# Attention heads taken in pairs on TensorE, with VectorE and ScalarE reordered by pairs, in a hybrid decoder block

### Which function is being tuned?

```python
def forgetting_attention(q, k, v, log_f):
    S = q.shape[2]
    cum = jnp.cumsum(log_f, axis=-1)
    ...
    for i in range(S // Q_BLOCK):            # Q_BLOCK = 128
        q0, q1 = i * Q_BLOCK, (i + 1) * Q_BLOCK
        s = jnp.einsum('bhqd,bhkd->bhqk', q[:, :, q0:q1], k[:, :, :q1],
                       preferred_element_type=jnp.float32) * scale
        s = s + cum[:, :, q0:q1, None] - cum[:, :, None, :q1]
        causal = (q0 + jnp.arange(Q_BLOCK))[:, None] >= jnp.arange(q1)[None, :]
        p = jax.nn.softmax(jnp.where(causal, s, neg), axis=-1)
        outs.append(jnp.einsum('bhqk,bhkd->bhqd', p.astype(v.dtype), v[:, :, :q1]))
    return jnp.concatenate(outs, axis=2)
```

### What does the change do?

- TensorE makes the scores of two heads in one go, and alternates between them: each matmul of the even head (partitions 0 to 63) is followed by the same one of the odd head (64 to 127). The scores have four banks (0, 1, 3, 5) in place of two, and are made one pair ahead.
- The values of a pair are made together too, alternating between array columns 0 to 63 and 64 to 127.
- The transposes have one bank in place of two. Between the parts of a pair stand four half units of the projection: scores of the next pair, half, transposes, half, transposes, half, values, half.
- VectorE takes three taps before the first maxima, then goes by pairs: the maxima of the next pair, a tap, the copy of the first transposes, a tap, the scaling of the next pair's first head, a tap, the second copy, the scaling of the next pair's second head, four taps, the output. The taps are the same ones in the same order.
- ScalarE takes the exponentials of the next pair between the copies of gate units, all of them before the first sigmoid of the gates.

```diff
-        S_B, PT_B, O_B, M_B = [0, 1], [2, 3], 4, [6, 7]
+        S_B, PT_B, O_B, M_B = [0, 1, 3, 5], 2, 4, [6, 7]
...
-            for h in range(HEADS):
+            def head_exp(h):
                 a.wait_ge(max_done, 2 * h + 2)
                 if h >= 2:
                     a.wait_ge(pT_done, h - 1)
...
-                if h >= 1:
-                    gate_out(h - 1)
-                if h == 6:
+            head_exp(0)
+            head_exp(1)
+            for h in range(0, HEADS, 2):
+                gate_out(h)
+                if h + 2 < HEADS:
+                    head_exp(h + 2)
+                    head_exp(h + 3)
+                    gate_out(h + 1)
+                if h == 4:
                     a.wait_ge(unit_out_act, 14)
                     a.activation(gates[:, 0:KD, :], gates[:, 0:KD, :], ACT.Sigmoid).then_inc(gates_ready, 1)
             gate_out(HEADS - 1)
...
-            for step in range(HEADS + 1):
-                if step < HEADS:
-                    head_max(step)
-                taps(1)
-                if step >= 1:
-                    head_norm(step - 1)
-                    head_pT(step - 1)
-                taps(2)
-                if step >= 2:
-                    head_out(step - 2)
-            head_out(HEADS - 1)
+            taps(3)
+            for h in (0, 1):
+                head_max(h)
+            for h in (0, 1):
+                head_norm(h)
+            for h in range(0, HEADS, 2):
+                more = h + 2 < HEADS
+                if more:
+                    head_max(h + 2)
+                    head_max(h + 3)
+                taps(1)
+                head_pT(h)
+                if more:
+                    taps(1)
+                    head_norm(h + 2)
+                taps(1)
+                head_pT(h + 1)
+                if more:
+                    head_norm(h + 3)
+                    taps(4)
+                else:
+                    taps(TAPS)
+                head_out(h + 1)
...
-            def scores(h):
-                b, base, j = bank[S_B[h % 2]], 64 * (h % 2), h // 2
-                if h >= 2:
-                    pe.wait_ge(exp_done, h - 1)
+            def scores(p):
+                heads = (2 * p, 2 * p + 1)
+                if p >= 2:
+                    pe.wait_ge(exp_done, 2 * p - 2)
                 for q, o, keys in ((0, 0, PART), (1, PART, SEQ)):
                     qs = slice(q * PART, (q + 1) * PART)
-                    mm(b[:, o:o + keys], qk[base:base + HD, j, qs], qk[base:base + HD, KC + j, 0:keys], start=True, stop=False)
-                    mm(b[:, o:o + keys], AU[base:base + 40, j, qs], BU[base:base + 40, j, 0:keys], start=False, stop=False)
-                    ins = mm(b[:, o + keys - PART:o + keys], ident_b[:, :], causal[:, :], start=False, stop=True)
-                ins.then_inc(s_done, 1)
+                    for h in heads:
+                        base = 64 * (h % 2)
+                        mm(bank[S_B[h % 4]][:, o:o + keys], qk[base:base + HD, p, qs], qk[base:base + HD, KC + p, 0:keys],
+                           start=True, stop=False)
+                    for h in heads:
+                        base = 64 * (h % 2)
+                        mm(bank[S_B[h % 4]][:, o:o + keys], AU[base:base + 40, p, qs], BU[base:base + 40, p, 0:keys],
+                           start=False, stop=False)
+                    for h in heads:
+                        ins = mm(bank[S_B[h % 4]][:, o + keys - PART:o + keys], ident_b[:, :], causal[:, :], start=False, stop=True)
+                        if q == 1:
+                            ins.then_inc(s_done, 1)
...
-            def values(h):
-                base, j = 64 * (h % 2), h // 2
-                pe.wait_ge(pT_out, h + 1)
-                if h % 2 == 0 and h >= 2:
-                    pe.wait_ge(o_out, j)
+            def values(p):
                 b = bank[O_B]
...
+                pe.wait_ge(pT_out, 2 * p + 2)
+                if p >= 1:
+                    pe.wait_ge(o_out, p)
+                for c, pc, t, first in ((0, 0, 0, True), (PART, PART, 0, True), (PART, SEQ, 1, False)):
+                    for h in (2 * p, 2 * p + 1):
+                        base = 64 * (h % 2)
+                        ins = mm(b[base:base + HD, c:c + PART], v_sb[:, t, h * HD:(h + 1) * HD], probT[:, h % 2, pc:pc + PART],
+                                 start=first, stop=(c == 0 or not first))
+                ins.then_inc(o_done, 2)
...
-            for h in range(HEADS):
-
-                if h + 1 < HEADS:
-                    scores(h + 1)
-                project_in(10 + h, (1,))
-                transposes(h)
-                if h + 1 < HEADS:
-                    arrived(UNIT_PIECE[11 + h])
...
-                    project_in(11 + h, (0,))
...
+            for p in range(HEADS // 2):
+                if p == 0:
+                    pe.wait_ge(ada2_out, 8)
+                if p + 1 < HEADS // 2:
+                    scores(p + 1)
+                gate_half(4 * p + 1)
+                transposes(2 * p)
+                gate_half(4 * p + 2)
+                transposes(2 * p + 1)
+                gate_half(4 * p + 3)
+                if p + 1 < HEADS // 2:
+                    values(p)
+                    gate_half(4 * p + 4)
                 else:
...
-                values(h)
+                    values(p)
```

More of the change, by code:

```diff
@@ L554, in _ @@
                     a.wait_ge(pT_done, h - 1)
[L555 to L560, removed]
-                if h >= 1:
-                    gate_out(h - 1)
-                if h == 6:
+                ps, o = bank[S_B[h % 4]], 6 if h % 2 == 0 else 10
+                a.activation(prob[:, h % 2, 0:PART], ps[:, 0:PART], ACT.Exp, bias=st2[:, o:o + 1],
+                             accum_out=st2[:, o + 2:o + 3])
+                a.activation(prob[:, h % 2, PART:3 * PART], ps[:, PART:3 * PART], ACT.Exp, bias=st2[:, o + 1:o + 2],
+                             accum_out=st2[:, o + 3:o + 4]).then_inc(exp_done, 1)
+            head_exp(0)
[7 more added lines that the diff above has]
+                if h == 4:
                     a.wait_ge(unit_out_act, 14)
@@ L814, in head_max @@
             def head_max(h):
-                ps = bank[S_B[h % 2]]
+                ps = bank[S_B[h % 4]]
                 v.wait_ge(s_done, h + 1)
@@ L832, in head_pT @@
                     v.wait_ge(o_done, h - 1)
-                v.tensor_copy(probT[:, h % 2, :], bank[PT_B[h % 2]][:, 0:3 * PART]).then_inc(pT_out, 1)
+                v.tensor_copy(probT[:, h % 2, :], bank[PT_B][:, 0:3 * PART]).then_inc(pT_out, 1)
             def head_out(h):
@@ L1198, in transposes @@
             def transposes(h):
                 pe.wait_ge(p_ready, h + 1)
-                if h >= 2:
-                    pe.wait_ge(pT_out, h - 1)
+                if h >= 1:
+                    pe.wait_ge(pT_out, h)
                 for i in range(3):
                     o = i * PART
-                    ins = tr(bank[PT_B[h % 2]][:, o:o + PART], prob[:, h % 2, o:o + PART], ident[:, :])
+                    ins = tr(bank[PT_B][:, o:o + PART], prob[:, h % 2, o:o + PART], ident[:, :])
                 ins.then_inc(pT_done, 1)
-            def values(h):
-                base, j = 64 * (h % 2), h // 2
-                pe.wait_ge(pT_out, h + 1)
-                if h % 2 == 0 and h >= 2:
-                    pe.wait_ge(o_out, j)
-                b = bank[O_B]
[L1213 to L1216, removed]
@@ L1222, in _, with gate_half @@
             pe.wait_ge(ada2_out, 6)
+            pe.wait_ge(ada2_out, 7)
             scores(0)
-            for h in range(HEADS):
-                if h + 1 < HEADS:
-                    scores(h + 1)
-                project_in(10 + h, (1,))
-                transposes(h)
-                if h + 1 < HEADS:
-                    arrived(UNIT_PIECE[11 + h])
[L1232 to L1235, removed]
-                    project_in(11 + h, (0,))
+            def gate_half(i):
+                u = 10 + i // 2
+                if i % 2 == 0:
+                    arrived(UNIT_PIECE[u])
+                    if u >= 12:
+                        pe.wait_ge(unit_out_act, 8 + u - 11)
+                project_in(u, (i % 2,))
+            for p in range(HEADS // 2):
[11 more added lines that the diff above has]
+                    gate_half(4 * p + 4)
                 else:
```

### What did one profiled run look like?

The page is one execution under the profiler, slowest core; times in us unless marked ns, Lnnn a source line. Parts: engine busy times, 40 slices in busy tenths (PEclk is TensorE's granted clock), DMA queues, the critical chain, the costliest instruction groups (busy, mean ns, idle before and its releaser), DMA issues.

```text
span 745.8 us, 10017 instructions
## 1 busy us (share of the span) xinstructions
PE 678.8 (91%) x3371; PEld 385.4 (52%) x3371; DVE 303.6 (41%) x690; ACT 168.3 (23%) x294; POOL 33.2 (4%) x61
## 2 busy tenths in 40 slices
PE   2899999899999999998999989899899998899895
PEld 0488866677878458664344334344333343344343
DVE  2247988756644258452222322231222222212314
ACT  2010133111441032122213213121221132213211
POOL 7001111000000001000000000000000000000001
PEclk9779999999999999999999999999999999999997
DMA  8997989433331000745699999999999999999971
GB/s 304 386 387 252 390 309 342 188 113 114 112 141 57 0 3 18 322 169 199 267 431 426 424 424 431 421 427 431 423 426 431 422 430 424 424 431 421 426 300 56
DMA packets 43132, 225.65 MB, mean 303 GB/s; under 512 B 3488, under 2 KB 3520, under 8 KB 29414
## 3 DMA queue, kind: packets, MB, share of 16 engines
q1 hardware_dynamic: 41528, 224.43, 74.7%
q10 hardware_dynamic: 1582, 0.94, 0.5%
HBM read 224.31 MB, written 1.05 MB: 302 GB/s over the span
## 4 chain that ended last, share of the span: by engine, by line
PE 55%; DMA 33%; DVE 5%; SPq 3%; issue 2%; ACT 1%; ACTq 0%; DVEq 0%
DMA raw<-n_w_experts_gate_up_dram 30%; PE bank L1131 13%; PE bank L1446 13%; PE bank L1395 4%; PE bank L1251 4%; PE bank L1283 4%; DMA ring<-in_w_ada_dram 3%; PE bank L1430 3%; PE bank L1159 2%; PE bank L1436 1%; DVE work L778 1%; SPq L323 1%; SPq L319 1%; PE bank L1406 1%; PE bank L1193 1%
## 5 line engine op out<-in xcount | busy, mean ns | idle before, releaser
L1131 PE MATMUL bank<-work,ring 128*128 128x256 f32 x512 | 116.7, 385 | 1.4 <-ACT work L500 1.4
L1446 PE MATMUL bank<-raw,hT 128*32 128x512 f32 x832 | 97.0, 620 | 19.7 <-DMA raw<-n_w_experts_gate_up_dram 19.7
L1131 PEld LDWEIGHTS bank<-work,ring 128*128 128x128 f32 x512 | 97.5, 193 | 16.7 <-issue 2.6
L1430 PE MATMUL bank<-raw,hT 128*128 128x512 f32 x224 | 99.9, 599 | 2.8 <-ACT hT L623 2.8
L1030 DVE TENSOR_TENSOR sg<-sg,bank 128x256 f32<-128x256 f32 x27 | 11.4, 421 | 170.1 <-ACT sg L632 170.1
L1446 PEld LDWEIGHTS bank<-raw,hT 128*32 128x32 f32 x832 | 31.3, 114 | 84.3 <-issue 84.3
L1406 PE MATMUL bank<-y,ST 128*128 128x512 f32 x224 | 71.2, 441 | 2.3 <-DVE y L1039 2.3
L1430 PEld LDWEIGHTS bank<-raw,hT 128*128 128x128 f32 x224 | 41.4, 190 | 61.0 <-issue 58.5
L1436 PE MATMUL bank<-raw,aT 128*128 128x512 f32 x112 | 51.7, 604 | 8.7 <-ACT aT L637 8.7
L641 ACT ACTIVATE y<-bank,wcol 128x512 fp32r<-128x512 f32 x54 | 34.1, 683 | 108.5 <-PE bank L1436 54.3
L632 ACT ACTIVATE sg<-bank 128x256 f32<-128x256 f32 x27 | 17.1, 634 | 180.9 <-PE bank L1446 99.4
(11 more groups left out here) (284 smaller groups left out, 614.1 us busy)
## 6 DMA issues: line engine op xcount, KB each, us to landing
raw<-n_w_experts_gate_up_dram SPq DMA_DIRECT2D x53, 2048.0 KB, 16.7
raw<-in_w_experts_down_dram SPq DMA_DIRECT2D x53, 1024.0 KB, 18.5
ring<-in_w_ada_dram SPq DMA_DIRECT2D x12, 2048.0 KB, 18.5
ring<-in_w_in_dram SPq DMA_DIRECT2D x9, 2048.0 KB, 13.3
ring<-in_w_out_dram SPq DMA_DIRECT2D x2, 2048.0 KB, 7.8
ring<-in_w_attn_out_dram SPq DMA_DIRECT2D x1, 2048.0 KB, 19.2
ring<-in_w_conv_out_dram SPq DMA_DIRECT2D x1, 2048.0 KB, 7.9
ring<-in_w_shared_gate_up_dram SPq DMA_DIRECT2D x1, 2048.0 KB, 7.9
```

Of the source, the lines that this page charges most:

```text
L1131: ins = mm(b[:, kk * SEQ:(kk + 1) * SEQ], w[:, k, m * PART:(m + 1) * PART], h1T[:, k, :], start=(k == 0), stop=(k == KD - 1))
L1430: ins = mm(psU[:, :], hT[:, k, :], wg[:, k, :], start=(k == 0), stop=(k == KD - 1))
L1446: ins = mm(psU[c:c + 32, :], hT[:, k, c:c + 32], w_gu(s)[:, k, :], start=(k == 0), stop=(k == KD - 1))
```

### How fast was the old version?

| what | us |
|---|---|
| median of 3 runs | 748.85 (748.68 to 752.86) |
| the profiled execution | 747.72 |
| its span | 745.8 |
| TensorE busy in the span | 678.8 (91%) |
| VectorE busy in the span | 303.6 (41%) |
| ScalarE busy in the span | 168.3 (23%) |
| attention, from the first scores to the first output projection | 129.2 to 214.6 |

### What was expected?

TensorE was taken to bound the attention, from 129 to 215 us. Waits of 5.0 us, scores 5.0 to 7.8 and values 0 to 2.4 sum to 10 to 15 us saved: 737.5 us, between 733.5 and 743.5.

### Did it help?

New time over old: 0.9768, so faster.

The changed kernel takes 732.17 us (median of 4 runs, 729.72 to 733.38) against 748.86 us before: a ratio of 0.9768, with a 95% interval of 0.9742 to 0.9793. That is 16.7 us less.

A forecast was written before the change was run, and what follows sets the result against it.

The forecast's parts named there:

- The waits: TensorE's attention waits, 2.7 us at first transposes and 2.3 us before even heads' values, lie on the path; 5.0 us go.
- The scores: In attention, a pair's scores take 2.1 to 2.8 us in place of 4.06, if different rows work together; 5.0 to 7.8 us.
- The values: In attention, a pair's values take 1.0 to 1.6 us in place of 1.6, on different columns; 0 to 2.4 us.
- the discount on the sum: Waits, scores and values in attention sum to 10 to 15 us, less if the rows of the array take turns.
- The other side: TensorE drains at each head change in attention, 0.36 us each, adding 22 us: about 765 us; chance of slower 0.03.

### Why was the prediction right in direction and too small in size?

The forecast was 737.5 us, 733.5 to 743.5, faster with a chance of 0.80. The kernel took 732.17 us: faster, and just below the range. **The main cause of the gain: TensorE's array does the work of two heads in the time of one, where they stand on different rows or columns and their matmuls alternate.** A pair's scores take 2.15 us where two heads took 4.06, and its values 0.81 us where they took 1.60; over four pairs that is 7.6 and 3.2 us. The rest is 5.4 us of waits that VectorE's new order takes away. The sum is 16.2 us, the measured attention 16.0 us shorter (85.3 to 69.4 us). More banks and scores made earlier are not the cause: with the same banks, the same lead and the two heads of a pair one after the other, a pair's scores took 4.10 us. ScalarE's new order was not run alone; TensorE waits for ScalarE in neither kernel's attention, and the sum leaves nothing for it.

- **The waits: right.** I said that TensorE's 2.7 and 2.3 us behind VectorE lie on the path, that both go and no new one comes. With VectorE's order alone changed in the old kernel the attention fell from 85.3 to 79.9 us and the time from 749.1 to 742.5 us, and in the changed kernel TensorE waits for no engine inside the attention. Of the 0.4 us beyond my 5.0, about half is the first transposes, which took 0.55 us behind their wait and 0.33 us elsewhere.
- **The scores: right in mechanism, at the top of the range.** I allowed 5.0 to 7.8 us and held that weight loading would keep a pair from half its time, at 2.1 to 2.8 us. It does not: the loads of both heads take 0.30 us where those of one took 0.29. That rows of the array work at the same time, which no row had shown, is shown now: with the scores of both heads put on the same rows, in the same order, a pair takes 3.44 us and not 2.15.
- **The values: mis-sized.** I gave them 0 to 2.4 us (1.0 to 1.6 us a pair), with no reason for the 1.0. They brought 3.2 us. With both heads' values put in the same columns, a pair takes 1.45 us and not 0.81, so this too is the array working in halves. One block for two heads makes the step from the projection to the values and back once and not twice, and that is the smaller part: 1.45 us in one block against 1.60 us in two. Ahead of a block of values the loading of weights stands idle for 0.33 us. The Trainium skill ("TensorEngine Tiling (Array Packing)", Key Properties) says that changing the tiling mode drains TensorE; the idle 0.33 us at that change fits, no run here isolates it.
- **The step that failed** is the size of the values' term, and with it the discount on the sum. With every term at its most, my sum came to 15.2 us: 5.0 for the waits, 7.8 for the scores, 2.4 for the values. The attention fell by 16.0 us. The values brought 0.8 us more than the most that I allowed, the waits 0.4 us more, the scores 0.2 us less. (The time fell by 16.7 us; 0.7 us of that lie outside the attention and are not accounted for.) And out of 10 to 15 us I named 11.4 as the likeliest, because the rows of the array might take turns and loading might bind. For columns the page before spoke against both. Four groups of 32 columns took 0.47 us (97.0 us for 208 times four) where one of 128 columns took 0.45 (99.9 us for 224); by that ratio two heads' values should take about 0.8 us, an estimate. And the loads of those groups did not add up, as this line of the page before shows: 832 loads of 114 ns, 95 us in all, kept the loading busy for 31.3 us.

```profile
L1446 PEld LDWEIGHTS bank<-raw,hT 128*32 128x32 f32 x832 | 31.3, 114 | 84.3 <-issue 84.3
```

- **The other side did not come.** It was that TensorE drains at each change of head (765 us). Two heads that alternate take about as long as one alone.

What did not come from the change: the profiled run after began its attention 3.6 us earlier, with a granted clock (the share of 2.4 GHz that TensorE got) of 0.86 and 0.97 from 20 to 40 and 40 to 60 us where the one before had 0.71 and 0.87; the code there is the same, and the old kernel with VectorE reordered and the new one with both heads' scores on the same rows began late as well (129 us). Behind the attention it gave 1.7 us back: the first expert's 16 matmuls took 8.84 us at a clock of 0.81, and 7.14 us at 1.00 before.

Open: what holds the odd head's values back by 0.28 us when they stand behind the even head's instead of alternating (1.07 us a pair against 0.81), and how the clock would fare if only the projection's half units stood differently; neither was tried.

### What carries over to other kernels?

Matmuls that contract over 64 rows or fewer, or fill 64 columns or fewer, are worth pairing with their like on the other half of the array, and alternating one by one: here two heads took about the time of one, scores and values alike, with loads included. Pair and alternate in one step: the same pairs issued head by head took 746.0 us, with most of the gain lost. The scores are what lost it, by 4.10 us a pair in place of 2.15 and by the lower clock that came with them; the values alone head by head took 1.07 us in place of 0.81. And look first for waits on an engine that has slack: moving VectorE's filler work alone brought a third of the gain.

### What did the runs show of the hardware that was not expected?

TensorE's granted clock fell while TensorE was busy without a break. With pairs issued head by head, it was 0.50 from 130 to 136 us, after 4.5 us of scores (125.5 to 130 us, clock 0.99). It fell again at both later pairs: inside the first of them (0.56 from 157 to 159 us), and behind the second, where a half unit of the projection ran 5.12 us in place of 3.5 (0.71 from 181.4 to 186.9 us). With both heads on the same rows it fell inside the second of the two pairs at the start, which stood back to back (0.65 from 132.5 to 137.7 us), and not behind a single pair of 3.44 us (1.00 from 158.3 to 161.8 us). In the attention of the kernel before, with two heads of scores at the start and then one at a time between half units, and of the kernel after, it stayed at 1.00. What in the work sets the fall off is not shown. The Trainium skill ("TensorE: Matmul & The Clock Gate", What's actually happening) ties the low clock to idle time; in these runs TensorE was busy throughout (6.00 of 6.00 us), so here the measurement goes further than the page.
